# Three more buffers for streamed expert weights: the residual, the constants and the arena lent as places

**Trace summary.** The page is one execution under the profiler, slowest core; times in us unless marked ns, Lnnn a source line. Parts: engine busy times, 40 slices in busy tenths (PEclk is TensorE's granted clock), DMA queues, the critical chain, the costliest instruction groups (busy, mean ns, idle before and its releaser), DMA issues.

```text
span 1201.2 us, 18750 instructions
## 1 busy us (share of the span) xinstructions
PE 1115.8 (93%) x7880; PEld 858.8 (71%) x7880; DVE 524.0 (44%) x996; ACT 427.2 (36%) x764; POOL 40.7 (3%) x46
## 2 busy tenths in 40 slices
PE   7999999999999999999999979978789998997776
PEld 6999999988578999999987735533369775442221
DVE  5665545785653665654775401100047542010001
ACT  5443344543453444343456401000044643110001
POOL 0000000030010000000300000000004000000000
PEclk9999999999999999999999989988889999999886
DMA  9844452462303555455385699999996849999995
GB/s 357 326 172 171 173 175 104 175 228 94 140 1 137 214 187 198 177 179 194 119 326 235 229 420 421 420 420 421 421 396 253 357 156 409 420 421 421 420 421 236
DMA packets 45913, 322.71 MB, mean 269 GB/s; under 512 B 5384, under 2 KB 5640, under 8 KB 7808
## 3 DMA queue, kind: packets, MB, share of 16 engines
q1 hardware_dynamic: 44304, 314.71, 66.6%
q0 software_dynamic: 688, 3.69, 0.9%
q10 hardware_dynamic: 832, 3.05, 0.7%
HBM read 320.36 MB, written 3.16 MB: 269 GB/s over the span
## 4 chain that ended last, share of the span: by engine, by line
PE 74%; DMA 16%; DVE 5%; ACT 2%; issue 2%; SPq 1%; ACTq 0%; DVEq 0%
PE bank L1250 13%; PE bank L1252 13%; PE bank L1251 13%; PE bank L1832 6%; DMA ring<-in_stream 5%; DMA arena<-in_stream 5%; PE bank L1260 4%; PE bank L1811 3%; PE bank L1846 3%; DMA G<-in_stream 2%; PE bank L1304 2%; DMA sq<-in_stream 2%; PE bank L1695 2%; DMA w_ukv<-in_stream 2%; PE bank L1314 2%
## 5 line engine op out<-in xcount | busy, mean ns | idle before, releaser
L1250 PE MATMUL bank<-r_hi,w_hi 128*128 128x272 f32 (+1 forms) x928 | 266.0, 287 | 0.0
L1252 PE MATMUL bank<-r_hi,w_lo 128*128 128x272 f32 (+1 forms) x928 | 265.3, 286 | 0.0
L1251 PE MATMUL bank<-r_lo,w_hi 128*128 128x272 f32 (+1 forms) x928 | 264.9, 285 | 0.0
L1974 DVE TENSOR_TENSOR w_lo<-ring,w_hi 128x2048 fp32r<-128x2048 f32 x65 | 148.9, 2292 | 127.9 <-ACT w_hi L855 127.9
L855 ACT ACTIVATE w_hi<-ring 128x2048 fp32r<-128x2048 f32 x65 | 124.5, 1917 | 207.1 <-PE bank L1252 207.1
L1250 PEld LDWEIGHTS bank<-r_hi,w_hi 128*128 128x128 f32 x928 | 175.9, 190 | 0.2
L1252 PEld LDWEIGHTS bank<-r_hi,w_lo 128*128 128x128 f32 x928 | 175.9, 190 | 0.0
L1251 PEld LDWEIGHTS bank<-r_lo,w_hi 128*128 128x128 f32 x928 | 175.5, 189 | 0.1
L2478 DVE TENSOR_TENSOR arena<-arena,bank 128x256 f32<-128x256 f32 x16 | 6.7, 422 | 236.5 <-ACT arena L1145 236.5
L1145 ACT ACTIVATE arena<-bank 128x256 f32<-128x256 f32 x16 | 6.1, 384 | 260.1 <-PE bank L1832 260.1
L1832 PE MATMUL bank<-arena 128*32 128x512 f32 x360 | 57.7, 721 | 27.4 <-DMA arena<-in_stream 16.8
(11 more groups left out here) (378 smaller groups left out, 1946.4 us busy)
## 6 DMA issues: line engine op xcount, KB each, us to landing
ring<-in_stream SPq DMA_DIRECT2D x153, 1024.0 KB, 5.1
arena<-in_stream SPq DMA_DIRECT2D x71, 1024.0 KB, 23.1
sm<-in_stream SPq DMA_DIRECT2D x17, 1024.0 KB, 25.4
G<-in_stream SPq DMA_DIRECT2D x10, 1024.0 KB, 22.4
w_ukv<-in_stream SPq DMA_DIRECT2D x10, 1024.0 KB, 23.4
xn<-in_stream SPq DMA_DIRECT2D x10, 1024.0 KB, 24.4
sq<-in_stream SPq DMA_DIRECT2D x10, 1024.0 KB, 25.3
mixT<-in_stream SPq DMA_DIRECT2D x8, 1024.0 KB, 25.0
```

The costliest lines, as they stand in the source:

```text
L1250: mm(dst, w_high, x_high, start=first, stop=False)
L1251: mm(dst, w_high, x_low, start=False, stop=False)
L1252: return mm(dst, w_low, x_high, start=False, stop=last)
L1974: V.tensor_tensor(w_lo[:, q % 2, :], chunk((A_FFN1, A_FFN2)[f] + q), w_hi[:, q % 2, :].bitcast(F32), ALU.subtract).then_inc(S("w_lo_ready" ...
```

**Starting point.**

| | us |
|---|---|
| median of 3 runs | 1204.39 (1203.93 to 1205.64) |
| the profiled execution, its time | 1202.97 |
| the profiled execution, its span | 1201.2 |
| TensorE busy, matmuls | 1115.8 (93%) |
| VectorE busy | 524.0 (44%) |
| ScalarE busy | 427.2 (36%) |

**Reference program.**

```python
def hybrid_layer(x, ...):
    hn = rms_norm(x, norm1_g)
    proj = jnp.einsum('bsd,df->bsf', hn, w_in)
    ya = mla_mixer(...)            # 8 heads
    yb = stick_breaking_mixer(...) # 4 heads
    yc = pool_mixer(...)
    mixed = jnp.concatenate([ya, yb, yc], axis=-1)
    x = x + jnp.einsum('bsm,md->bsd', mixed, w_out)
    x = x + hier_moe(rms_norm(x, norm2_g), w_group, b_group, w_expert, b_expert, w_gate, w_up, w_down)
    return x

def hier_moe(h, ...):              # 4 groups of 8 experts, d_expert 256
    # one group per token, in it two experts, weights in combine
    for g in range(N_GROUPS):
        a = jnp.einsum('nd,edf->nef', t, w_gate[g])
        b = jnp.einsum('nd,edf->nef', t, w_up[g])
        hid = jax.nn.silu(a) * b * combine[:, g, :, None]
        y = y + jnp.einsum('nef,efd->nd', hid, w_down[g])
    return y.reshape(B, S, D)
```

**Modification.** The first layer of the second block gets 24 places, and so does the second. New places are a ninth slice of the arena, the constants table `cst` from column 256 on, and `hT` in both layers. To free them, `x_tm`'s neighbours are packed: `xg` is kept once and not twice, `sl` and `hp` share their columns, `slotw` moves into spent gains and into a part of `cst`, squares move partly to `o_sb`. With `hT` overwritten, the first layer's residual is put into PSUM by 16 matmuls of the normalised tokens with a diagonal of the token roots, and VectorE copies the sums at the end. The constants, and the second layer's small weights, are loaded again on SyncE's queue, among the second layer's input chunks. The last gain goes to an expert place after the last chunk.

```diff
-NS2 = 21
+NS2 = 24
...
-        ASLOTS = 8
-        LATE = AR - ASLOTS * CH
+        ASLOTS = 9
+        LATE = AR - 8 * CH
...
-        slotw = carve("slotw", at["x_tm"], 2, 2, P)
-        xg = carve("xg", at["slotw"], 2, KT, P)
-        sl = carve("sl", at["xg"], 256)
-        hp = carve("hp", at["sl"], 256)
+        slotw = [v.rearrange("p (t n) -> p t n", t=2) for v in (gn[:, G_LAM:G_LAM + 4 * ADK], cst[:, C_IC + T2:C_IC + 2 * T2])]
+        xg = carve("xg", at["x_tm"], KT, P)
+        hp = carve("hp", at["xg"], 256)
+        sl = hp
...
+        S_HT, S_CST = S_AR + ASLOTS, S_AR + ASLOTS + 1
+        slot_at += [flat(hT), cst[:, C_PICK:C_PICK + CH]]
...
-                     + ring_slot[0:4] + [S_AR + 7, S_MIX, S_ROOT])
+                     + [ring_slot[0], S_CST, S_AR + 7, S_AR + 8] + ring_slot[1:4] + [S_MIX, S_ROOT, S_HT])
...
-            return order + ([S_HT] if l == LAYERS - 1 else [])
+            return order
+
+        def last_slots(order):
+
+            rest = [j for j in order if j != S_CST]
+            return rest[0:8] + [S_CST] + rest[8:]
...
+            if j == S_CST:
+                return [("scores_taken", m1), ("pool_d_ready", 2 * l + 1)]
+            if j in (S_AR + 7, S_AR + 8):
                 return [("o_ready", m1)]
...
             for n in range(NS, NCHUNK):
+                if n == A_IN2[1] + 3:
+                    for name, v in [freed[last_use(0, S_CST)], ("slots_turned0", QUADS)]:
+                        sp.wait_ge(S(name), v)
+                    sp.dma_start(cst[:, C_PICK:C_STK], consts[:, C_PICK:C_STK]).then_inc(S("consts_loaded"), 16)
+                if n == A_OUT2[1]:
+                    sp.wait_ge(S("moe_used"), QUADS * QCH)
+                    sp.dma_start(sm, small2[1]).then_inc(S("small2_loaded"), 16)
                 load(n)
+            for name, v in [freed[ROW_CHUNK]]:
+                sp.wait_ge(S(name), v)
+            sp.dma_start(gain_row, last_gain).then_inc(S("gains_loaded"), 16)
...
+                def residual_turned():
+                    pe.wait_ge(S("diagonals_ready"), 2)
+                    for d in range(KT):
+                        for t in range(2):
+                            mm(y_part(d)[:, P * t:P * t + P], x_tm[:, t, P * d:P * d + P], hs[:, t, :],
+                               start=d % 2 == 0 and t == 0, stop=True, skip_group_check=True)
...
                     gather(1)
+                    if not last:
+                        residual_turned()
                     turn_hidden(0)
...
+                if l + 1 < LAYERS:
+                    for t in range(2):
+                        V.tensor_scalar(hs[:, t, :], ident, tok_root[:, t:t + 1], None, ALU.mult).then_inc(S("diagonals_ready"), 1)
...
-                    V.tensor_tensor(h, bank[d // 2][:, T2 * (d % 2):T2 * (d % 2) + T2], h, ALU.add
-                                    ).then_inc(S("residual_ready"), 1)
+                    V.tensor_copy(h, bank[d // 2][:, T2 * (d % 2):T2 * (d % 2) + T2]).then_inc(S("residual_ready"), 1)
```

More of the change, by code:

```diff
@@ L297, in build @@
         tok_rstd = carve("tok_rstd", at["tok_root"], 2)
-        assert at["tok_rstd"] <= LATE
+        assert at["tok_rstd"] <= AR - ASLOTS * CH
         spare = lambda v, lo, n: v.rearrange("p a b -> p (a b)")[:, lo:lo + n].rearrange("p (a b) -> p a b", a=2)
@@ L305, in build, with tile_square @@
         o_sb = G.rearrange("p a b -> p (a b)")[:, CH:CH + D]
-        logT = sl[0:100, :]
-        tile_squares = xg.rearrange("p a k n -> p (a k n)").rearrange("p (k n) -> p k n", k=KT)
+        logT = hs.rearrange("p f n -> p (f n)")[0:100, :]
+        low_squares, high_squares = (v.rearrange("p (k n) -> p k n", k=4) for v in (xg.rearrange("p k n -> p (k n)"), o_sb))
         square_sum = hp[:, :]
-        comb_bc = carve("comb_bc", 0, 2, QE, T2)
-        silm = carve("silm", at["x_tm"], 512)
+        def tile_square(d):
+            return low_squares[:, d, :] if d < 4 else high_squares[:, d - 4, :]
+        comb_bc = carve("comb_bc", at["x_tm"], QE, T2)
+        silm = o_sb[:, 0:512]
         um = rstd.rearrange("p a b -> p (a b)")[:, 0:512]
         hm = carve("hm", at["xg"], 512)
-        combT = carve("combT", at["hp"], T2)
-        xd = xg.rearrange("p a k n -> p (a k n)").rearrange("p (k n) -> p k n", k=KT)
+        combT = carve("combT", at["x_tm"], T2)
+        xd = carve("xd", 0, KT, T2)
         otok = carve("otok", 0, 2, D)
@@ L327, in build, with moe_slots @@
         slot_at += [arena[:, AR - (j + 1) * CH:AR - j * CH] for j in range(ASLOTS)]
+        S_HT, S_CST = S_AR + ASLOTS, S_AR + ASLOTS + 1
+        slot_at += [flat(hT), cst[:, C_PICK:C_PICK + CH]]
         assert len(slot_at) == NS2
-        S_HT = NS2
-        slot_at.append(flat(hT))
-        def moe_slots(l, ring_slot):
+        def moe_slots(ring_slot):
             order = ([S_AR + 1, ring_slot[4], S_AR, ring_slot[5], S_G, S_UKV, S_XN, S_SQ, S_SM] + [S_AR + j for j in range(2, 7)]
-                     + ring_slot[0:4] + [S_AR + 7, S_MIX, S_ROOT])
+                     + [ring_slot[0], S_CST, S_AR + 7, S_AR + 8] + ring_slot[1:4] + [S_MIX, S_ROOT, S_HT])
             assert sorted(order) == list(range(NS2))
-            return order + ([S_HT] if l == LAYERS - 1 else [])
+            return order
+        def last_slots(order):
+            rest = [j for j in order if j != S_CST]
+            return rest[0:8] + [S_CST] + rest[8:]
         bank = [ctx.enter_context(nc.psum_tensor(f"bank{i}", [P, 512], F32)) for i in range(8)]
@@ L352, in build @@
         upper = cst[:, C_UP:C_UP + P]
-        gain_row = cst[:, C_NM:C_NM + D]
         def pick_halves(t):
@@ L556, in slot_open @@
                 return [("x_turned", 2 * l + 2)]
-            if j == S_AR + 7:
+            if j == S_CST:
+                return [("scores_taken", m1), ("pool_d_ready", 2 * l + 1)]
+            if j in (S_AR + 7, S_AR + 8):
                 return [("o_ready", m1)]
@@ L577, in build @@
                     turn, around = 0, slot_of[A_IN2[l]:A_IN2[l] + NS]
-                order = moe_slots(l, around)
-                j = order[(n - MOE_AT[l]) % len(order)]
+                order = moe_slots(around)
+                if n - MOE_AT[l] >= QUADS * QCH - NS2:
+                    order = last_slots(order)
+                j = order[(n - MOE_AT[l]) % NS2]
             waits = [last[j]] if last[j] else []
-            if l is not None and j >= NS and n - MOE_AT[l] < len(order):
+            if l is not None and j >= NS and n - MOE_AT[l] < NS2:
                 waits = slot_open(l, j)
@@ L587, in build, with last_use @@
             last[j] = freed[n]
+        def last_use(l, j):
+            return max(n for n in range(MOE_AT[l], MOE_AT[l] + QUADS * QCH) if slot_of[n] == j)
+        ROW_CHUNK = MOE_AT[LAYERS - 1] + QUADS * QCH - NS2
+        gain_row = slot_at[slot_of[ROW_CHUNK]][:, 0:D]
         def up_part(w, q):
@@ L631, in loaded, with dense_count @@
             eng.wait_ge(slot_sem(n), 16 * loads_of[n])
+        def dense_count(e):
+            return (2 * QE - 1) * (e // QE) + 2 * (e % QE) + 1
         def key_tiles(u):
@@ L670, in _ @@
             sp.dma_start(cst[:, C_PICK:], consts[:, C_PICK:]).then_inc(S("consts_loaded"), 16)
[L671 to L674, removed]
+            sp.dma_start(rb[:], rel_bias).then_inc(S("tables_loaded"), 16)
+            sp.dma_start(bcst, bias_consts).then_inc(S("tables_loaded"), 16)
+            sp.dma_start(w_uk, wuk).then_inc(S("tables_loaded"), 16)
+            sp.dma_start(w_uv, wuv).then_inc(S("tables_loaded"), 16)
             sp.dma_start(sm, small2[0]).then_inc(S("small2_loaded"), 16)
             for n in range(NS, NCHUNK):
+                if n == A_IN2[1] + 3:
[5 more added lines that the diff above has]
+                    sp.dma_start(sm, small2[1]).then_inc(S("small2_loaded"), 16)
                 load(n)
+            for name, v in [freed[ROW_CHUNK]]:
+                sp.wait_ge(S(name), v)
+            sp.dma_start(gain_row, last_gain).then_inc(S("gains_loaded"), 16)
             for n in range(4):
@@ L703, in _ @@
                 pool.dma_start(G[:, h, :], src).then_inc(S("G_loaded"), 16)
-            nc.gpsimd.memset(qz[64:128, 0, :, :], 0.0).then_inc(S("query_cleared"), 1)
-            nc.gpsimd.memset(qz[0:64, 1, :, :], 0.0).then_inc(S("query_cleared"), 1)
-            pool.wait_ge(S("query_cleared"), 2)
+            nc.gpsimd.memset(qz[64:128, 0, :, :], 0.0).then_inc(S("pool_cleared"), 1)
+            nc.gpsimd.memset(qz[0:64, 1, :, :], 0.0).then_inc(S("pool_cleared"), 1)
+            pool.wait_ge(S("pool_cleared"), 2)
             for g in range(*SEG_B):
@@ L724, in _ @@
                     pool.wait_ge(S("residual_ready"), 8 * 5)
-                nc.gpsimd.memset(upad[:, :, 0:16], 0.0).then_inc(S("pad_ready"), 1)
-                pool.wait_ge(S("pad_ready"), l + 1)
+                nc.gpsimd.memset(upad[:, :, 0:16], 0.0).then_inc(S("pool_cleared"), 1)
+                pool.wait_ge(S("pool_cleared"), 2 + l + 1)
```

(67 more changed lines are left out.)

**After the run.** Run time went down by 1.1%.

| | before | after |
|---|---|---|
| median, us | 1204.16 (1203.93 to 1205.64, 4 runs) | 1189.55 (1187.65 to 1192.25, 4 runs) |
| ratio to before | | 0.9885 (0.9868 to 0.9903) |
| the profiled execution, its time / span, us | 1202.97 / 1201.2 | 1192.25 / 1190.3 |

The ratio is 13.8 us less, between 11.7 and 15.9; the medians are 14.6 us apart. The traced execution after is the slowest of its four.

A forecast was written before the change was run, and what follows sets the result against it. The prediction took both expert stages as bound by the transfer of expert chunks, 2.50 us each at 419 GB/s. It summed 1204.4 - 7.5 - 5.0 + 0.3 = 1192.2 us, between 1189.8 and 1195.8.

The forecast's parts named there:

- Three more places in the first layer: First expert stage: 24 places for 21, filled before the first refill, each taking off one 2.50 us chunk; 7.5 us less.
- Two more places in the second layer: Second expert stage: 24 places for 22, filled before the first refill, each taking off one 2.50 us chunk; 5.0 us less.
- The residual's 16 matmuls: First expert layer: added TensorE work of about 1.9 us, where TensorE waits for the first product anyway.
- A first refill delayed by these matmuls: First expert stage: the added residual work was charged 0.3 us of delay to the first refill of a used place.
- The reload of the constants: Second layer's input: 1.2 MB, about 2.8 us, behind the third chunk; the fourth's split comes over 10 us after landing.
- The feared way to the other side: Second layer's start: transfers run dry, constants come ahead of needed chunks, some 15 us late, 1207 us; slower given 0.03.
- the sum: Whole kernel: 1204.4 us less 7.5 and 5.0 for the added places, plus 0.3 of refill delay, giving 1192.2 us.

**Why the prediction was right, and where its terms were off.**

**The main cause.** The change makes the kernel 13.8 us faster by the ratio of 0.9885 because more expert chunks lie in SBUF when the first place of each expert stage is refilled: three more in the first layer and two more in the second. From a few us behind that refill on the transfer runs at its ceiling to the end of the stage (415 to 425 GB/s in every stretch of 10 us from 695 and from 998 us on), so each chunk of 1.05 MB that landed earlier takes about 2.5 us off. With the same 24 places, but the new ones filled only together with the first refill, the kernel took 1202.16 us beside 1202.46 for the kernel before, ratio 0.9992: the whole gain was gone. Neither the size of the buffer during the stage nor the rest of the rebuilding makes it.

The Trainium skill gives, on the page "DMA: Bandwidth & Descriptors" in the section "Bandwidth", 425 GB/s as measured for one core alone with a transfer of 16 MB issued from GpSimd. The traces here come near it, with 420 GB/s in the 30 us slices of both expert stages, for chunks of 1.05 MB queued one behind the other.

**Three more places in the first layer, forecast at 7.5 us.** Right. From the first refill to the second layer's first matmul it takes 197.02 us before and 188.93 us after, 8.1 us less; over all pairs of traces with and without these three chunks it is 7.2 to 8.1 us. With the new places in the first layer only the kernel took 1195.11 us, 7.2 us less than before (4.6 to 9.7).

**Two more places in the second layer, forecast at 5.0 us.** Right within what was measured. Without the residual's matmuls, with 24 places, the first matmul on the last chunk of the stage starts 184.46 us after the first refill (1175.91 - 991.45); with all of the change but 22 places, the first matmul on the chunk two ahead of the last starts 184.47 us after it (1184.67 - 1000.20). At the same moment the stream is two chunks further, 2 x 2.5 us. From the first refill to the first store it takes 194.71 to 194.94 us with a lead of 22 chunks, 189.70 with 24 and without the residual's matmuls, and 191.03 in the trace after, where TensorE ran at a granted clock of 0.50 near the end. Timed, the whole change less the run with the new places in the first layer only leaves 6.6 us (13.8 - 7.2), known to some 3 us either way. The two landings in the chain of waits, with 24 places and with 22:

```profile
1147.12 28.74 DMA hT<-in_stream
1175.91 1.11 PE bank L1873 x8
```

```profile
1157.85 26.77 DMA w_ukv<-in_stream
1184.67 1.71 PE bank L1878 x8
```

**The residual's 16 matmuls, put at 1.9 us and behind a wait of TensorE.** This step was wrong twice over. They take 3.57 us: the measure was a row of the gather, x32 in 3.77 us before, and its 32 are records, two to each float32 matmul, so it had 16 matmuls too. And TensorE waits there for less than 1 us: the first down matmul comes 4.26 us after the gather with them and 0.97 us without. The 3.3 us still cost nothing, for another reason: eight refills, 20 us of transfer, were issued between 691.98 and 698 us, before these matmuls begin at 701.70, and the windows from 695 to 710 us show 419 to 428 GB/s. With these matmuls left out the kernel took 1189.16 us, a ratio of 0.9892 (0.9869 to 0.9916) against 0.9885 with them; 3.3 us less would be 0.9858.

**A first refill delayed by these matmuls, 0.3 us.** Right in size by luck. From the end of the first layer's last mixer matmuls (669.75 us before, 673.72 after) to the first refill it takes 18.03 us before and 18.26 after. But the residual's matmuls begin only 9.7 us behind that refill, and without them the stretch takes 18.26 us as well. The 0.23 us lie ahead of the first gather, in one step of the routing on VectorE that takes 0.65 us and took 0.42; why is not shown.

**The reload of the constants is waited for by nothing.** Right, but with far less to spare than was said. The reload stands ahead of the second layer's fourth input chunk, and more than 10 us were to lie between the landing of that chunk and its split on ScalarE. The split that was read for it, at 905.55 us before, is the fifth chunk's. The fourth chunk's is this row of ScalarE's timeline, before and after:

```profile
894.28 1.90 ACT L845 ACTIVATE w_ukv_r<-ring 128x2048 fp32r<-128x2048 f32 x1
```

```profile
890.39 1.90 ACT L878 ACTIVATE w_ukv_r<-ring 128x2048 fp32r<-128x2048 f32 x1
```

From the second layer's first matmul to this split it takes 9.48 us in both (884.80 to 894.28, 880.91 to 890.39), so nothing waits. But in the trace after the fourth chunk is issued behind the reload at 872.36 us and lands 16.6 us later, 1.4 us ahead of its split. The feared way to the other side, a second layer that starts some 15 us late because its first chunks or the constants come late, did not occur: the stretch from its first matmul to its first refill got shorter, 114.12 to 113.61 us.

**What the sum left out.** It gave 12.2 us less; the ratio gives 13.8 (11.7 to 15.9), so the sum is inside what was measured, though the median of 1189.55 us lies a quarter of a us below the range that was given, 1189.8 to 1195.8. Half a us comes from the second layer's mixer, by the traces of every kernel built on the change, whatever its places, against the one trace before; which part of the change makes it was not tried. The rest, about 1 us, is less than the timing resolves. The two traces differ by more, 15.1 us from the first refill to the first store, since the traced execution of before had a slow end: one scatter took 3.75 us at a granted clock of 0.50, the 1.2 GHz level, and then 0.63, and 1.96 us in runs where the clock had risen. Between waits for chunks TensorE had been busy for 1.94, 2.22, 3.00, 2.60 and 3.02 of each 4 us from 1164 to 1184 us. The Trainium skill, "TensorE: Matmul & The Clock Gate", section "What's actually happening", says that "the default state is throttled, and activity releases the throttle"; the rows here agree in part: in the trace of before 0.50 holds from 1184 to 1188 us, after that stretch of waits for chunks, and in the trace of the change with 21 and 22 places the clock rises from 0.76 to 1.00 over these 8 us as TensorE works on.

**What to carry to other kernels.**

Where a stage is bound by a stream of weights, look at the transfers just ahead of it and not in it: windows with 0 to 33 GB/s before a stage at 420 are where more buffers pay, and each chunk moved there was worth its transfer time, 2.5 us. Count the chunks that land before the first refill, not the buffers: the same 24 buffers, filled one wait too late, were worth nothing. Work that went to TensorE inside such a stage was free, though it delayed TensorE by 3.3 us, because eight refills, 20 us of transfer, were queued. And see which chunk a row belongs to before a margin is read from it: the margin of more than 10 us belonged to the next chunk, and the one that counted was 1.4 us.

**What the runs showed of the hardware.**

A row of the chain that says x32 for float32 matmuls of 128 x 128 stood for 16 of them in the code, at 0.24 us each (3.77 / 16). And the same code, in the first block, ran at different granted clocks from one execution to the next. In the traces of the kernel before, of the kernel after, and of the change with late fills, with fewer places, with the new places in the first layer only and without the residual's matmuls, the clock was 1.00, 0.83, 0.74, 0.74, 1.00 and 0.91 from 300 to 320 us and 0.91, 0.85, 1.00, 1.00, 0.83 and 1.00 from 340 to 360. The first matmul of the second SwiGLU layer, behind these stretches, started at 386.06, 390.01, 388.07, 387.89, 388.20 and 386.31 us, last where both were low. That is up to 4.0 us, nearly as much as two of the five places are worth, and it is why the stages were compared from mark to mark.
